# Moving the output tail, bonus, centring and gate work of a chunked RWKV-7 scan to earlier places in each tile's instruction order

**Profile.** One profiled execution on the slowest core, in us unless ns is written; L12 is line 12 of the kernel. 1 busy time (PEld: TensorE's weight loads), 2 busy tenths in 40 slices (PEclk: granted clock), 3 DMA queues, 4 the chain that ended last, 5 costly groups with the idle time before them and its releaser, 6 DMA issues. The chain is left out here.

```text
span 1693.9 us, 45781 instructions
## 1 busy us (share of the span) xinstructions
PE 1486.2 (88%) x18148; PEld 911.6 (54%) x18149; DVE 874.5 (52%) x1937; ACT 566.6 (33%) x1264; POOL 449.8 (27%) x971
## 2 busy tenths in 40 slices
PE   4799999987788888888888998499889999999976
PEld 3644444434466666766765455355445555555542
DVE  3248578624568877777774334433223333333327
ACT  3211897771334443554543121011111111111122
POOL 6500356760101101110100000133333433344321
PEclk9899999998899999999999998599999999999998
DMA  9713443333020311011040754589999999999945
GB/s 326 222 38 128 182 149 112 134 128 100 1 41 4 111 49 49 2 49 49 2 126 20 274 193 165 200 321 406 407 407 407 393 397 380 406 407 362 396 172 238
DMA packets 136144, 336.71 MB, mean 199 GB/s; under 512 B 14500, under 2 KB 56748, under 8 KB 134992
## 3 DMA queue, kind: packets, MB, share of 16 engines
q1 hardware_dynamic: 126752, 316.09, 49.9%
q0 software_dynamic: 9264, 18.86, 3.2%
HBM read 303.09 MB, written 37.25 MB: 201 GB/s over the span
## 5 line engine op out<-in xcount | busy, mean ns | idle before, releaser
L2194 PE MATMUL psX<-arena 128*32 128x256 f32 x5376 | 331.0, 387 | 15.8 <-DMA arena<-in_e_up_dram 10.5
L2194 PEld LDWEIGHTS psX<-arena 128*32 128x32 f32 x5376 | 167.0, 111 | 136.1 <-issue 43.2
L2205 PE MATMUL psP<-arena 128*32 128x256 f32 x2688 | 160.7, 379 | 10.2 <-issue 9.7
L523 ACT ACTIVATE arena<-arena 128x1024 bf16<-128x1024 f32 (+5 forms) x138 | 134.2, 973 | 31.1 <-POOL arena L481 27.2
L824 PE MATMUL psX<-arena 128*128 128x512 f32 x320 | 140.9, 595 | 3.4 <-DVE arena L730 1.9
L824 PE MATMUL psP<-arena 128*128 128x512 f32 x320 | 141.1, 596 | 3.0 <-DVE arena L730 1.5
L2104 DVE TENSOR_TENSOR arena<-arena,pair_cols 128x256 f32<-128x256 f32 x85 | 36.2, 426 | 199.4 <-PE psX L2194 199.4
L2205 PEld LDWEIGHTS psP<-arena 128*32 128x32 f32 x2688 | 88.4, 110 | 68.8 <-issue 14.8
L2065 ACT ACTIVATE arena<-psX 64x256 f32<-64x256 f32 x84 | 31.7, 377 | 251.7 <-PE psX L2194 251.7
L2024 POOL DMA_INDIRECT arena<-xn_rows,arena x84 | 88.0, 1047 | 74.1 <-POOL arena L2021 70.5
L2034 POOL DMA_INDIRECT expert_rows<-arena x84 | 85.5, 1018 | 74.1 <-POOL arena L2031 74.1
(11 more groups left out here) (442 smaller groups left out, 2634.8 us busy)
## 6 DMA issues: line engine op xcount, KB each, us to landing
arena<-in_e_gate_dram SPq DMA_DIRECT2D x32, 2048.0 KB, 14.6
arena<-in_e_up_dram SPq DMA_DIRECT2D x32, 2048.0 KB, 18.4
arena<-in_e_down_dram SPq DMA_DIRECT2D x32, 2048.0 KB, 17.5
arena<-in_ada_w_dram SPq DMA_DIRECT2D x12, 2048.0 KB, 13.9
proj_T<-arena SPq DMA_DIRECT2D x36, 256.0 KB, 2.0
arena<-in_x_dram SPq DMA_DIRECT2D x16, 512.0 KB, 5.9
arena<-in_w_in_dram SPq DMA_DIRECT2D x4, 2048.0 KB, 8.8
arena<-in_final_ada_w_dram SPq DMA_DIRECT2D x4, 2048.0 KB, 10.2
```

Source lines behind the costliest of these rows:

```text
L523: link(act, act.activation(junk_bf[:, 0:n], score[k][:, 0:n], ACT.Sign, scale=s_sgn[k], bias=s_neg[k], accum_out=s_sum[k]), "counted", k, i)
L2194: mm = pe.matmul(psum["X0"][BLK * c_:BLK * c_ + BLK, 0:DE // 2], xT[:, r, g, :], w[:, 2 * g + r, DE // 2 * h:DE // 2 * (h + 1)], start=(j ...
L2205: mm = pe.matmul(psum["P0"][BLK * g:BLK * g + BLK, 0:QD], hidT[:, f, h, :], down_w[u][:, KE // 2 * h + f, QD * g:QD * g + QD], start=(i == ...
```

**Starting point.**

| | before |
|---|---|
| median of three runs | 1693.93 us (1692.87 to 1695.66) |
| profiled execution: time, span | 1695.66 us, 1693.9 us |
| TensorE (PE) busy | 1486.2 us, 88% |
| VectorE (DVE) busy | 874.5 us, 52% |
| ScalarE (ACT) busy | 566.6 us, 33% |
| GpSimd (POOL) busy | 449.8 us, 27% |
| granted TensorE clock, mean | 0.954 |

**Computes.**

```python
def rwkv7_time_mix(p, shift_mu, w0, w_decay_up, a0, w_aaa_up, w_gate_up, k_k, k_a, r_k, gn_g, gn_b):
    ...
    log_w = -jax.nn.softplus(-(w0 + jnp.tanh(wl) @ w_decay_up)) - 0.5
    decay = jnp.exp(-jnp.exp(log_w.astype(f32)))
    a = jax.nn.sigmoid(a0 + al @ w_aaa_up)
    g = jax.nn.sigmoid(gl) @ w_gate_up
    kk = heads(k * k_k)
    kk = kk / jnp.maximum(jnp.sqrt(jnp.sum(kk * kk, axis=-1, keepdims=True)), 1e-12)
    k = k * (1 + (a - 1) * k_a)
    ...
    def step(state, inp):
        r_t, w_t, k_t, v_t, kk_t, a_t = inp
        sa = jnp.einsum('bhij,bhj->bhi', state, -kk_t)
        state = (state * w_t[:, :, None, :] + sa[..., None] * (kk_t * a_t)[:, :, None, :]
                 + v_t[..., None] * k_t[:, :, None, :])
        return state, jnp.einsum('bhij,bhj->bhi', state, r_t)
    ...
    y = ((y - mu) * lax.rsqrt(var + GN_EPS)).reshape(B, S, RWKV_WIDTH) * gn_g + gn_b
    bonus = (jnp.sum(r_h * k_h * r_k, axis=-1, keepdims=True) * v_h).reshape(B, S, RWKV_WIDTH)
    return ((y + bonus) * g).astype(p.dtype)

def reference(...):
    ...
        y_rwkv = rwkv7_time_mix(...)
        y_dsa = dsa_mix(q, ckv, q_idx, k_idx, w_idx, ...)
        mixed = jnp.concatenate([y_rwkv, y_dsa], axis=-1) @ w_out[l]
```

**Modification.** No operation is added or dropped; the order on each engine changes. On VectorE the mean and the centring of the tile before (`centre`), its variance (`y_var`), scaling and gate (`finish`) go from levels 3 and 4 and from behind the levels to the head of the tile and to levels 1 to 3; `prepare` of the next tile moves to levels 2 to 4, with the bonus products in the same step as the modified keys; fillers in the levels now stand behind `tt_turned`, not between `xs` and the attention. The mask of AA goes ahead of the first attention head. On TensorE the transposes of the finished output (`turn_out`) go from behind the products of C to level 4, and the transposes of v, the spread of kk and the gate product to level 5, ahead of the W products; the bonus sums stand behind them. ScalarE and GpSimd follow this order (squares at the head, `mix_out` at level 4, gate rows at level 5, the root of the output ahead of the next tile's `prepare`), and the store of the finished RWKV rows moves up in SyncE's order. One wait, `g_rows` on `y_out` of two tiles before, is dropped.

```diff
@@ -914,6 +914,8 @@
                     if t:
                         sp.wait_ge(*at("mix_dsa", t - 1))
                         sp.dma_start(mix_d[4:8, :, tile(ATTEND[t - 1])].rearrange("c p s -> p c s"), mixT[:, 4:8, :]).then_inc(*(sig("dsa_stored", t - 1, by=16) if t < NT else (mix_stored, 16)))
+                        sp.wait_ge(*at("mix_rwkv", t - 1))
+                        sp.dma_start(mix_d[0:4, :, tile(t - 1)].rearrange("c p s -> p c s"), mixT[:, 0:4, :]).then_inc(*(sig("rwkv_stored", t - 1, by=16) if t < NT else (mix_stored, 16)))
                     if t == NT - 1:
                         sp.wait_ge(*at("nat_b", NT - 1))
                         sp.wait_ge(*at("v_turned", NT - 1))
@@ -933,9 +935,6 @@
                         sp.wait_ge(*at("b_turned", NT - 1))
                         sp.wait_ge(*at("k_turned", NT - 1))
                         sp.dma_start(gate_row, mod_d[0:1, :].to_broadcast([P, D])).then_inc(*sig("gate_row", 0, by=16))
-                    if t:
-                        sp.wait_ge(*at("mix_rwkv", t - 1))
-                        sp.dma_start(mix_d[0:4, :, tile(t - 1)].rearrange("c p s -> p c s"), mixT[:, 0:4, :]).then_inc(*(sig("rwkv_stored", t - 1, by=16) if t < NT else (mix_stored, 16)))
                     if t + 1 < NT:
                         load_queries(t + 1)
                 sp.wait_ge(*at("wout_loaded", 1))
@@ -981,10 +980,10 @@
                     link(pool, pool.tensor_tensor(decI, ends, spread, ALU.mult), "dec_i", t)
                     pool.wait_ge(*at("low4", t, 1))
                     link(pool, pool.tensor_tensor(TT[:, :, 1, :, :], low4, spread, ALU.add), "t_first", t)
+                    if t:
+                        output_roots(t - 1)
                     if t + 1 < NT:
                         prepare(t + 1)
-                    if t:
-                        output_roots(t - 1)
 
             @block.scalar
             def _(act):
@@ -1043,8 +1042,6 @@
                     link(act, act.activation(V[:, t % 2].rearrange("p q g i -> p (q g i)"), psum["T0"], ACT.Copy), "v_rows", t)
                     yield
                     act.wait_ge(*at("g_done", t))
-                    if t >= 2:
-                        act.wait_ge(*at("y_out", t - 2))
                     link(act, act.activation(grow[:, t % 2, :], psum["T0"], ACT.Copy), "g_rows", t)
                     yield
 
@@ -1085,6 +1082,8 @@
                     ahead = prepare(t + 1) if t + 1 < NT else iter(())
 
                     next(turns, None)
+                    if t:
+                        square(t - 1)
                     next(turns, None)
                     for l in range(1, LEVELS):
                         next(turns, None)
@@ -1103,12 +1102,13 @@
                         elif l == 3:
                             act.wait_ge(*at("k_turned", t))
                             link(act, act.activation(Krows.rearrange("p q g j -> p (q g j)"), psum["T0"], ACT.Copy), "k_rows", t)
-                            if t:
-                                square(t - 1)
                         if l in (1, 2):
                             next(ahead, None)
+                        if l == 4 and t:
+                            mix_out(t - 1)
                         if l == 5 and t + 1 < NT:
                             decays(t + 1)
+                            next(ahead)
                             next(ahead)
                     for g in range(2):
                         act.wait_ge(*at("w_done", t, g))
@@ -1122,9 +1122,6 @@
                     for c_ in range(2):
                         link(act, act.activation(Cs[:, c_], by_q(f"T{c_}", CHUNK), ACT.Copy), "c", t, c_)
                     next(turns, None)
-                    if t:
-                        mix_out(t - 1)
-                    next(ahead, None)
                     next(turns, None)
                     next(turns, None)
                 square(NT - 1)
@@ -1175,17 +1172,16 @@
                     dve.wait_ge(*at("aaa_tanh", t, NPAIR - 1))
                     step(dve.tensor_scalar(av, av, 0.5, 0.5, ALU.mult, ALU.add))
                     yield
+                    step(dve.scalar_tensor_tensor(out=g4(kmod), in0=g4(av), scalar=-1.0, in1=over(c_ka, P), op0=ALU.add, op1=ALU.mult))
+                    step(dve.scalar_tensor_tensor(out=g4(kmod), in0=g4(kmod), scalar=1.0, in1=pm_both[:, t % 2, 4:8, :], op0=ALU.add, op1=ALU.mult))
                     dve.wait_ge(*at("kk_rs", t))
                     link(dve, dve.tensor_copy(g8(rnb), over(s_kk[:, 8:16], HEAD)), "kk_rs_wide", t)
-                    step(dve.scalar_tensor_tensor(out=g4(kmod), in0=g4(av), scalar=-1.0, in1=over(c_ka, P), op0=ALU.add, op1=ALU.mult))
-                    step(dve.scalar_tensor_tensor(out=g4(kmod), in0=g4(kmod), scalar=1.0, in1=pm_both[:, t % 2, 4:8, :], op0=ALU.add, op1=ALU.mult))
+
+                    step(dve.tensor_tensor(g4(sgd), pm_both[:, t % 2, 0:4, :], g4(kmod), ALU.mult))
+                    link(dve, dve.tensor_tensor(g4(sgd), g4(sgd), over(c_rk, P), ALU.mult), "bonus", t)
                     yield
                     dve.wait_ge(*at("kk_spread", t))
                     link(dve, dve.tensor_tensor(kkr, kkr, psum["T1"], ALU.mult), "kk", t)
-                    yield
-
-                    step(dve.tensor_tensor(g4(sgd), pm_both[:, t % 2, 0:4, :], g4(kmod), ALU.mult))
-                    link(dve, dve.tensor_tensor(g4(sgd), g4(sgd), over(c_rk, P), ALU.mult), "bonus", t)
                     yield
                     dve.wait_ge(*at("bonus_done", t))
                     link(dve, dve.tensor_copy(s_bon[t % 2], psum["W1"][:, 0:8]), "bonus_rows", t)
@@ -1251,18 +1247,21 @@
                         link(dve, dve.tensor_tensor(AbB[:, g, :, 0:2, :], psum[f"T{g}"].rearrange("p (q a t) -> p q a t", q=NPAIR, a=2), two_masks, ALU.mult), "ab", t, g)
                     Tt0 = TT[:, :, 0, :, :]
                     link(dve, dve.tensor_tensor(Tt0, AbB[:, :, :, 0, :], m_lvl[:, 0, :].unsqueeze(1).unsqueeze(1).to_broadcast([P, 2, NPAIR, CHUNK]), ALU.mult), "high4", t)
-                    next(turns, None)
                     if t:
                         dve.wait_ge(*at("t_first", t - 1))
                     for g in range(2):
                         link(dve, turned(low4[:, g], TT[:, g, 0]), "low4", t, g)
                     for g in range(2):
+                        dve.wait_ge(*at("aa_done", t))
+                        link(dve, dve.tensor_tensor(AA[:, g], by_q(f"W{g}", CHUNK), each(m_low[:, :], NPAIR), ALU.mult), "aa", t, g)
+                    if t:
+                        centre(t - 1)
+                    next(turns, None)
+                    for g in range(2):
                         dve.wait_ge(*at("ak_done", t))
                         link(dve, dve.tensor_tensor(AkT[:, g], psum[f"T{g}"].rearrange("p (q a t) -> p q a t", q=NPAIR, a=2), two_masks, ALU.mult), "ak", t, g)
                     next(turns, None)
-                    for g in range(2):
-                        dve.wait_ge(*at("aa_done", t))
-                        link(dve, dve.tensor_tensor(AA[:, g], by_q(f"W{g}", CHUNK), each(m_low[:, :], NPAIR), ALU.mult), "aa", t, g)
+                    next(tail, None)
                     whole = dx[:, :, CHUNK:CHUNK + 1].to_broadcast([P, NH, CHUNK])
                     for l in range(1, LEVELS):
                         if l == 1:
@@ -1272,17 +1271,6 @@
                             for g in range(2):
                                 dve.wait_ge(*at("x_done", t, l, g))
                                 link(dve, dve.tensor_tensor(Xs[:, g], by_q(f"X{g}", CHUNK), each(m_lvl[:, l, :], NPAIR), ALU.mult), "xs", t, l, g)
-                        if l == 2:
-                            link(dve, dve.tensor_tensor(g8(hatK), by8(natK), whole, ALU.mult), "hat_k", t)
-                        elif l == 3:
-                            if t:
-                                centre(t - 1)
-                            next(ahead, None)
-                        elif l == 4:
-                            next(tail, None)
-                            next(tail, None)
-                        elif l == 5:
-                            next(ahead, None)
                         next(turns, None)
                         if l == 1:
                             link(dve, dve.tensor_tensor(g8(hatB), by8(natB), whole, ALU.mult), "hat_b", t)
@@ -1293,19 +1281,21 @@
                         if l < LEVELS - 1:
                             for g in range(2):
                                 link(dve, turned(TT[:, g, 1], TT[:, g, 0]), "tt_turned", t, l, g)
-                    next(ahead, None)
+                        if l == 1:
+                            link(dve, dve.tensor_tensor(g8(hatK), by8(natK), whole, ALU.mult), "hat_k", t)
+                        if l in (1, 2, 3):
+                            next(tail, None)
+                        if l in (2, 3, 4):
+                            next(ahead, None)
                     next(ahead, None)
```

(19 more changed lines are left out.)

**Forecast.** The back and forth between TensorE and VectorE was taken to bound a tile: 4.4 us saved against 3.6 us longer levels, net 0.8 us in each of seven tiles, turning 1693.9 into about 1689 us, range 1673 to 1704.

**Outcome.** Slower: a run takes 2.8% more time than it did.

The change makes the kernel slower: 1741.33 us (1739.58 to 1745.84) against 1693.4 us (1690.5 to 1695.66); the ratio is 1.028, 95% interval 1.0253 to 1.0306. The profiled execution after spans 1738.4 us.

The account below looks back on a forecast made before the run.

Parts of the forecast that it names:

- VectorE would pick up the products G and M earlier: Behind the levels: bonus and output tail, 5.1 us, no longer stand ahead of VectorE's pick-up of G and M.
- the centring ahead of the first masked head: Head of the tile: VectorE's centring holds TensorE in its order; part of the slower case, about 1704 us.
- the way to a slower kernel: Head and levels: TensorE is held, levels grow 6 us against 4.4 saved, about 1704 us; chance of slower 0.30.
- the gate product waiting for the rows of v: TensorE's order: this wait holds TensorE, the slower case's other part; levels grow 6 us against 4.4 saved.
- the price of the work in the head and the levels: Head and levels: moved VectorE work, about half taken up by idle stretches, makes the levels 3.6 us longer.
- what is saved behind the levels: Behind the levels: VectorE picks up G and M earlier and TensorE can follow, 4.4 us off a tile.

**Why the prediction was wrong.**

The prediction was 1689 us, 5 us faster; the kernel took 1741.3 us, 48 us slower than the 1693.4 us of before.

**The main cause.** The change takes work of VectorE from behind the levels, where little was to be gained by it, and puts much of it where TensorE and VectorE hand over to each other and VectorE had next to no idle time: the head of the tile, and levels 4 and 5 of the scan's loop. Before the change VectorE idled there for 9.7 of 76.4 us and 6.2 of 75.9 us, summed over seven tiles, but for 22.8 of 57.9 us in level 3 and 47.8 of 156.9 us behind the levels. Over these tiles the head grew by 27.9 us, levels 4 and 5 by 25.9 us, and the stretch behind the levels shrank by 12.2 us only. With the preparation of the next tile alone moved the kernel took 1725.3 us against 1694.9, and levels 4 and 5 carried that loss (+29.0 us in its profiled execution); with the output's tail alone moved it took 1713.5 us, and the head carried it (+30.4 us). The two halves add up to 49 us. VectorE's busy time shows the same: 44.0 us of its work left the stretch behind the levels and 31.8 us of idle time came in its place, while the 14.8 us that came into the head and the 21.3 us in levels 4 and 5 were paid in full and more.

**What the prediction had right.** It said that VectorE would pick up the products G and M earlier, and that the centring ahead of the first masked head could hold TensorE. Both came: in tile 5 G and M are picked up 7.3 us behind the levels (11.1 before), and TensorE stands for 4.15 us in the head for the masked head. It named the second as the way to a slower kernel, 1704 us, and gave slower a chance of 0.30. The other half of that way, the gate product waiting for the rows of v, did not come; TensorE runs it at 809.39 with no idle time before it.

**The step that failed first: the price of the work in the head and the levels.** The prediction took 3.6 us a tile, on the reading that idle stretches take up to about half of the moved work. The head and the levels grew by 54.7 us over seven tiles, 7.8 us a tile. The idle stretches it read (1.20 and 1.30 us in tile 5) lie in levels 1 and 3, and in levels 2 and 3 the reading held: 7.3 us of work over seven tiles cost 0.8 us there. Most of the moved work went elsewhere. From the first result of level 3 to the end of level 5 of tile 5 VectorE was busy for 11.57 of 12.31 us, and 3.02 us more work made this stretch 3.17 us longer. Where a wait did stand behind the new work, it took it up: with four operations of the tail left out, 2.2 us a tile less in front of level 3 gave nothing over six tiles, and 0.73 us a tile less in front of level 4 gave 4.8 us, their full time and a little more. In level 5 the price is not VectorE's alone: with two operations of the preparation left out, 1.45 us a tile less in front of its `xs`, it shrank by 3.2 us of 10.2, since TensorE, held up in level 4 and slow behind it, was then what VectorE waited for.

**The head.** The 2.5 us a tile of centring and variance there are done in front of three things that TensorE and ScalarE wait for: the first masked head, the first exponentials (behind the squares, which wait for the centring), and the mask that frees the bank for the transposes. Undoing one after the other only passed the wait on: with the masked head early again TensorE waited 3.22 us for the exponentials, with the squares put later as well 2.26 us for the bank, and the head stayed at 104 us for seven tiles. In tile 5 of that last kernel TensorE's product for AkT ends at 766.2 us, and VectorE takes it at 770.23, when the centring that stands ahead of it is done. The Trainium skill, "PSUM — Partial Sum Buffer", section "Engine vs sequencer instructions", has the queues of ScalarE, VectorE and GpSimd as strictly first in, first out; the trace agrees. Of the 27.9 us by which the head grew in the changed kernel, 14.8 us are VectorE's work and the other 13.2 us are idle time of VectorE. How that idle time divides between the three waits and the slow clock behind them was not separated by a run; at least 5.8 us of it is the clock.

**The step that failed second: what is saved behind the levels.** The prediction took 4.4 us a tile off, since VectorE would pick up G and M that much earlier; it was 12.2 us over seven tiles, 1.7 us a tile. The late pick-up was not what TensorE waited for before the chain through the state Z. In tile 5 before the change VectorE is done with G and M of the first chunk at 780.75 us, the chain starts at 785.55 us, and the profile puts TensorE's idle times in between down to ScalarE (0.65 and 0.62 us in the rows below, and 0.83 us ahead of the gate product):

```profile
780.33 0.42 DVE L1307 TENSOR_TENSOR arena<-psX,arena 128x256 f32<-128x256 f32 x1
...
781.60 0.85 PE L1376 MATMUL psT<-ident,arena 128*128 128x128 f32 x6 [0.65 <-ACT arena L1123]
783.07 0.63 PE L1429 MATMUL psT<-ident,arena 128*128 128x128 f32 x4 [0.62 <-ACT arena L1020]
```

In all eight tiles the pick-up was done 3.4 us or more ahead of the chain. What did save time in tile 5 is that the bonus sums, the output's transposes and the gate product left TensorE's way from G and M to the chain, which took 8.9 us and not 12.0. Part of that was given back: TensorE now spreads kk and makes the gate product (1.06 and 1.10 us) ahead of the W products and the bonus sums (1.05 us) behind them, so that G and M start 5.9 us behind the levels and not 4.7, and VectorE waits 4.87 us for the last head's logits. The preparation's share of the move saved nothing there: with it alone the stretch was 3.8 us longer, and with the tail alone it was as short as with both (144.7 us).

**The clock.** It was in none of the prediction's terms. TensorE's granted clock fell to 0.50, which is 1.2 GHz of its two levels, behind the stand in the head, and the products that follow take 1.98 us where 1.15 us is usual; over the seven tiles TensorE's busy time rose from 340.9 to 365.4 us for the same instructions. The windows of two microseconds in tile 5 of the changed kernel show the fall (columns: length, busy time of TensorE, its weight loads, VectorE, ScalarE and GpSimd, granted clock, share of the DMA engines, GB/s):

```profile
766.00:768.00 2.00, 0.98 (x32) 0.73 (x31) 1.86 (x5) 0.00 (x0) 0.44 (x1) 1.00 0.00 0
768.00:770.00 2.00, 0.00 (x0) 0.00 (x0) 1.88 (x4) 0.00 (x0) 0.82 (x1) 0.92 0.00 0
770.00:772.00 2.00, 0.87 (x4) 0.54 (x4) 1.92 (x4) 1.56 (x3) 0.00 (x0) 0.50 0.00 0
772.00:774.00 2.00, 2.00 (x28) 1.29 (x26) 1.45 (x4) 0.10 (x2) 0.00 (x0) 0.50 0.00 0
774.00:776.00 2.00, 2.00 (x20) 1.63 (x16) 1.50 (x3) 1.20 (x3) 1.01 (x1) 0.50 0.00 0
776.00:778.00 2.00, 2.00 (x19) 1.20 (x19) 0.62 (x1) 1.70 (x5) 1.92 (x2) 0.87 0.00 0
778.00:780.00 2.00, 1.85 (x64) 1.71 (x61) 1.53 (x5) 1.45 (x4) 0.20 (x1) 1.00 0.04 8
```

The Trainium skill, "Advanced Engine Details and Errata", section "Clock Domains", says that TensorE's array is gated to 1.2 GHz when idle; the 0.50 behind the idle stretch agrees. But the clock is not the main cause. With products that nobody reads put into TensorE's idle stretches the granted clock of the stage rose from 0.88 to 0.97 and the kernel took 1744.6 us, no less; the head alone got 5.8 us shorter. In level 4 the added products fitted into the wait, the granted clock was 1.00 in tiles 1 to 6, and the level took 49.8 us where the changed kernel took 50.9 and the kernel before 34.6. In level 5 they cost time of their own, so what the clock costs there stays open; VectorE's idle time in that level, in which such a cost would have to show, rose by 1.8 us in all.

**What to carry to other kernels.**

An idle stretch takes up moved work only if it stands at the very place where the work is put: read the timeline level by level, and price work at a place without waits in full, plus what the other engine loses by standing. Ask also what bounds the stretch that the work leaves; if the other engine's chain is nearly as long, little comes back there. In an in-order engine, look for everything that stands behind the moved piece, not only for the next consumer: taking away one wait shows the next.

**What the runs showed of the hardware that had not been expected.**

TensorE's clock also fell behind shorter stands. In tile 5 after the change it idled for 2.72 us ahead of the second product of level 4, and the granted clock was 0.60 and 0.54 in the two windows of two microseconds that follow, and 1.00 again from 804 us on, as these windows show (the clock is the number ahead of the last two):

```profile
798.00:800.00 2.00, 0.49 (x16) 0.49 (x18) 1.86 (x5) 0.00 (x0) 0.00 (x0) 1.00 0.00 0
800.00:802.00 2.00, 2.00 (x33) 1.55 (x28) 1.90 (x5) 0.11 (x1) 0.00 (x0) 0.60 0.00 0
802.00:804.00 2.00, 2.00 (x38) 1.88 (x38) 1.90 (x4) 1.51 (x3) 0.00 (x0) 0.54 0.29 86
804.00:806.00 2.00, 2.00 (x32) 1.66 (x28) 1.90 (x4) 0.36 (x2) 0.00 (x0) 1.00 0.18 54
```
